# A whole chunk of 64 own tokens on every other core, and none on its neighbour

## What was changed

Cores 0, 2, 4 and 6 take a chunk of 64 own tokens each; cores 1, 3, 5 and 7 run the same program on zero tokens. On those, a constant `beyond` of 128 is added to the indices found in layers 0 and 1, which puts every expert index past the bounds given to the gathers, and rows past the bounds aren't moved. The 64 own tokens stand in two copies on the partitions, each with four heads, so layer 1 has 64 slots. Operands of bq, o1, pq1 and of layer 1's diagonals have 64 columns and fill two column halves of the array, in two banks of PSUM. Tokens ahead of the start of the sequence are now zeros instead of tokens from its end. The layer-1 attention bias goes through a buffer in memory (`bias1`) instead of four small selections on TensorE.

```diff
-OWN = T // CORES
+OWN = CHUNK
 COPIES = P // OWN
+WIDTH = D // COPIES
+JOBS = (0, None, 1, None, 2, None, 3, None)
 SLOTS = (PH * TOPK, PH * TOPK // COPIES)
...
+        def alternating(n, banks):
+            return [(g, copy_rows(g // len(banks)), banks[g % len(banks)]) for g in sorted(range(n), key=lambda g: g % len(banks))]
...
             for x in range(blocks):
-                for g in range(COPIES):
-                    last = nc.tensor.matmul(ps[quadrant(g), to, 0:n], operand(k0 + x), rows[:, x, g, :],
+                for g, part, bank in alternating(UNIT // (blocks * n), to):
+                    last = nc.tensor.matmul(ps[part, bank, 0:n], operand(k0 + x), rows[:, x, g, :],
...
-                nc.vector.tensor_copy(b["itf"][:, rows, :], b["it"][:, rows, :])
+                nc.vector.tensor_scalar(b["itf"][:, rows, :], b["it"][:, rows, :], beyond[:, 0:1], None, ALU.add)
...
                 g.indirect_dma_start(both(unit), None, rows,
-                                     bass.IndirectOffsetOnAxis(ap=peers[layer]["idx"][:, k:k + 1], axis=0)).then_inc(landing(unit), 16)
+                                     bass.IndirectOffsetOnAxis(ap=peers[layer]["idx"][:, k:k + 1], axis=0),
+                                     bounds_check=EXPERTS - 1, oob_is_err=False).then_inc(landing(unit), 16)
...
-                for q in range(QUARTERS):
-                    to, width = (ps[:, q, :], P) if layer == 0 else (ps[quadrant(q), V1_BANK, :], OWN)
+                to_parts = [(q, slice(0, P), q) for q in range(QUARTERS)] if layer == 0 else alternating(QUARTERS, V1_BANKS)
+                for q, part, bank in to_parts:
+                    to, width = ps[part, bank, :], (P, OWN)[layer]
...
-def of_core(core, x):
-
-    end = CHUNK * (core // 2 + 1)
+def of_core(job, x):
+
+    end = 0 if job is None else CHUNK * (job + 1)
...
-    tokens = np.roll(x, T - end, axis=0)
+    tokens = np.where(keys[:, None] >= 0, x[keys], np.float32(0))
...
+            "beyond": np.full((P, 1), NKEYS if job is None else 0, np.float32)}
```

More of the change, by code:

```diff
@@ L45 @@
 NKEYS = 128
+EXPERTS = NKEYS * NKEYS
 PH = 8
@@ L266, in build @@
         ratio = sb("ratio", [P, 3, 1])
-        mx1 = sb("mx1", [P, KVH, 2])
-        es1 = sb("es1", [P, KVH, 2])
-        den1 = sb("den1", [P, KVH, 2])
+        mx1 = sb("mx1", [P, KVH, 4])
+        es1 = sb("es1", [P, KVH, 4])
+        den1 = sb("den1", [P, KVH, 4])
         oT = g_row[:, 0:2 * NB].rearrange("p (k t) -> p k t", t=P)
@@ L309, in build @@
             xT = sb("xT", [P, 2 * 4, P], c=c)
-            g_last = sb("g_last", [P, NB], c=c)
+            g_last = sb("g_last", [P, WIDTH], c=c)
+            bias1 = sb("bias1", [P, 2, KVH, 2, P], c=c)
         with ExitStack() as c:
-            h_own = sb("h_own", [P, NB], c=c)
-            xs = sb("xs", [P, NB], c=c)
+            h_own = sb("h_own", [P, WIDTH], c=c)
             own_sum = sb("own_sum", [P, 1], c=c)
[L315 to L318, removed]
             with ExitStack() as c2:
+                kvT = sb("kvT", [P, KC, P], c=c2)
+            with ExitStack() as c2:
+                pq1T = sb("pq1T", [P, KC // COPIES, COPIES, OWN], c=c2)
+            s1 = sb("s1", [P, KVH, 2, 2, P], c=c)
+            with ExitStack() as c2:
+                piece1 = sb("piece1", [P, WIDTH], c=c2)
+            xs = sb("xs", [P, WIDTH], c=c)
+            with ExitStack() as c2:
+                with ExitStack() as c3:
+                    bqT = sb("bqT", [P, KC, OWN], c=c3)
+                o1T = sb("o1T", [P, KC, OWN], c=c2)
+                with ExitStack() as c3:
+                    squares1 = sb("squares1", [P, WIDTH], c=c3)
+                pT1 = sb("pT1", [P, 2, 2, 2, P], c=c2)
                 k1 = sb("k1", [P, KVH * HD], c=c2)
@@ L355, in build @@
         kT_zeroed, copies_in = sem("kT_zeroed"), sem("copies_in")
-        own_bias, bias1_ready = sem("own_bias"), sem("bias1_ready")
+        bias1_stored, bias1_in = [sem(f"bias1_stored{x}") for x in range(2)], sem("bias1_in")
         scored1, s1_min, p1_ready, p1_normed, p1_turned, pt1_ready, pv1_done, o1_op = map(
@@ L640, in piece_turn @@
             if i >= K1:
-                pe.wait_ge(bq_op, QUARTERS)
+                pe.wait_ge(kv_op, QUARTERS)
+            if i == Q1:
+                pe.wait_ge(own_ready, 1)
             bank = piece_bank(i)
-            for x in range(4):
+            for x in range(8 if i == Q1 else 4):
                 to, col = slice(x * P, (x + 1) * P), slice(x * P, (x + 1) * P)
@@ L652, in piece_turn @@
                 else:
-                    last = nc.tensor.transpose(ps[:, bank, to], piece1[:, col], ident[:, :])
+                    last = nc.tensor.transpose(ps[:, bank + x // 4, x % 4 * P:(x % 4 + 1) * P], piece1[:, col], ident[:, :])
             last.then_inc(qk_turned, 1)
@@ L676, in piece_out @@
             else:
-                ins = nc.scalar.activation(qT1[:, :, :, :].rearrange("p g x t -> p x g t"),
-                                           ps[:, bank, :].rearrange("p (x g t) -> p x g t", x=4, t=OWN), ACT.Copy, scale=gqk[:, 1:2])
+                heads = qT1[:, :, :, :].rearrange("p (g v) x t -> p v x g t", g=COPIES)
+                for v in range(KVH // COPIES):
+                    ins = nc.scalar.activation(heads[:, v], ps[:, bank + v, :].rearrange("p (x g t) -> p x g t", x=4, t=OWN),
+                                               ACT.Copy, scale=gqk[:, 1:2])
             ins.then_inc(qk_out, 1)
@@ L718, in weigh @@
             last.then_inc(pv_done, 1)
[L720 to L725, removed]
         def attend_pe(pe, slot):
@@ L860, in scores1_pe @@
                 pe.wait_ge(qk_out, Q1 + 1)
-                pe.wait_ge(own_ready, 1)
                 pe.wait_ge(evac, GROUP0["kv"] + 1)
[L863 to L866, removed]
+            for j in range(2):
+                for m in range(2):
+                    dims = slice(m * HD, (m + 1) * HD)
+                    last = nc.tensor.matmul(scores1(m, j, kvh), qT1[dims, kvh, 2 * j:2 * j + 2, :].rearrange("p x t -> p (x t)"),
+                                            kT1[dims, kvh, :], start=True, stop=True)
             last.then_inc(scored1, 1)
@@ L872, in least1_dve @@
                 v.wait_ge(scored1, KVH)
-                v.wait_ge(bias1_ready, KVH)
+                v.wait_ge(bias1_in, 16 * 4)
             for m in range(2):
-                last = nc.vector.tensor_tensor_reduce(
-                    out=s1[:, m, kvh, :], in0=scores1(m, kvh), in1=bias1[:, m, kvh, :], scale=-1.0, scalar=-LOWEST,
-                    op0=ALU.add, op1=ALU.min, accum_out=mx1[:, kvh, m:m + 1])
+                for j in range(2):
+                    last = nc.vector.tensor_tensor_reduce(
+                        out=s1[:, kvh, m, j, :], in0=scores1(m, j, kvh), in1=bias1[:, j, kvh, m, :], scale=-1.0, scalar=-LOWEST,
+                        op0=ALU.add, op1=ALU.min, accum_out=mx1[:, kvh, 2 * m + j:2 * m + j + 1])
             link(last)
@@ L883, in probs1_act @@
             a.wait_ge(s1_min, kvh + 1)
[L884 to L888, removed]
+            for x in range(4):
+                least, part = mx1[:, kvh, x:x + 1], s1[:, kvh, x // 2, x % 2, :]
+                nc.scalar.activation(es1[:, kvh, x:x + 1], sink[:, kvh, x:x + 1], ACT.Exp, bias=least)
+                last = nc.scalar.activation(part, part, ACT.Exp, bias=least, scale=-1.0, accum_out=den1[:, kvh, x:x + 1])
             last.then_inc(p1_ready, 1)
@@ L894, in norm1_dve @@
             link(nc.vector.reciprocal(den1[:, kvh, :], den1[:, kvh, :]))
-            part = s1[:, :, kvh, :]
-            nc.vector.tensor_tensor(part, part, den1[:, kvh, :].unsqueeze(2).to_broadcast([P, 2, P]), ALU.mult).then_inc(p1_normed, 1)
+            part = s1[:, kvh, :, :, :].rearrange("p m j t -> p (m j) t")
+            nc.vector.tensor_tensor(part, part, den1[:, kvh, :].unsqueeze(2).to_broadcast([P, 4, P]), ALU.mult).then_inc(p1_normed, 1)
         def turned1(kvh):
-            return ps[:, 5 + 2 * (kvh % 2), 0:2 * P]
+            return ps[:, 5 + 2 * (kvh % 2), :]
         def turn1_pe(pe, kvh):
             pe.wait_ge(p1_normed, kvh + 1)
-            for m in range(2):
-                last = nc.tensor.transpose(turned1(kvh)[:, m * P:(m + 1) * P], s1[:, m, kvh, :], ident[:, :])
+            for x in range(4):
+                last = nc.tensor.transpose(turned1(kvh)[:, x * P:(x + 1) * P], s1[:, kvh, x // 2, x % 2, :], ident[:, :])
             last.then_inc(p1_turned, 1)
@@ L908, in copy1_act @@
             a.wait_ge(p1_turned, kvh + 1)
-            nc.scalar.copy(pT1[:, :, kvh, :], turned1(kvh).rearrange("p (m t) -> p m t", m=2)).then_inc(pt1_ready, 1)
+            nc.scalar.copy(pT1[:, kvh % 2, :, :, :].rearrange("p m j t -> p (m j t)"), turned1(kvh)).then_inc(pt1_ready, 1)
         def weighed1(rows, kvh):
-            return ps[rows, 6 * (kvh % 2), 0:P]
+            return ps[rows, 4 + 2 * (kvh % 2), 0:2 * P]
         def weigh1_pe(pe, kvh):
@@ L971, in own_pe @@
```

(66 more changed lines are left out.)

65 lines of the change are left out of this document (32 added, 33 removed).

## What the kernel has to compute

```python
def peer(h, w_query, sub_keys, u, v):       # for each block of tokens
    q = (xt @ w_query).reshape(tokens, 8, 2, 128)
    sc = einsum('thpd,pnd->thpn', q, sub_keys)
    s_top, i_top = top_k(sc, 16)
    cand = s_top[:, :, 0, :, None] + s_top[:, :, 1, None, :]
    s_fin, j = top_k(cand.reshape(tokens, 8, 256), 16)
    experts = take_along_axis(cand_idx, j)   # 128 experts per token
    g = softmax(s_fin)
    a = gelu(einsum('thkd,td->thk', u[experts], xt))
    return einsum('thk,thkd->td', g * a, v[experts])

for layer in range(2):
    h = h + (diff_attention if layer == 0 else sliding_window_attention)(rms_norm(h), ...)
    h = h + peer(rms_norm(h), ...)
    if layer == 0: k_sh, v_sh = shared_kv(h, ...)
```

## Where the time went without the edit

| | |
|---|---|
| median of 3 runs | 1564.89 us |
| lowest, highest | 1563.61, 1586.07 us |
| the profiled execution's own time | 1575.16 us |
| its span | 1573.2 us (core 5, the slowest; all cores 1552.5 to 1573.2) |
| TensorE busy | 1095.1 us (70%) |
| VectorE busy | 744.7 us (47%) |
| ScalarE busy | 381.6 us (24%) |
| GpSimd busy | 248.8 us (16%) |
| DMA | 485.21 MB, mean 308 GB/s; gathers 343.70 MB, 64.7% of 16 engines' span |
| chain that ended last | DMA 57%, TensorE 24%, issue 10%, VectorE 4% |

### Profiler output for the unedited kernel

The page is one execution under the profiler, slowest core; times in us unless marked ns, Lnnn a source line. Parts: engine busy times, 40 slices in busy tenths (PEclk is TensorE's granted clock), DMA queues, the critical chain, the costliest instruction groups (busy, mean ns, idle before and its releaser), DMA issues.

```text
span 1573.2 us, 10604 instructions; the slowest of 8 cores (1552.5 to 1573.2 us)
## 1 busy us (share of the span) xinstructions
PE 1095.1 (70%) x3558; PEld 537.4 (34%) x3558; DVE 744.7 (47%) x1310; ACT 381.6 (24%) x766; POOL 248.8 (16%) x226
## 2 busy tenths in 40 slices
PE   4979999999877667776677676666765876623323
PEld 3757787655432222222222222222222421200000
DVE  4737777455855545445454334334333210264343
ACT  4637667353311111111111111111110120021010
POOL 2031110000221111111112212221110000113220
PEclk9989999999998998889988989999897975555555
DMA  9985675488799999999999999999999999899998
GB/s 278 294 254 185 205 234 191 162 273 280 263 332 337 340 338 337 338 340 339 337 337 341 337 341 340 339 342 337 342 340 338 338 332 338 290 329 343 342 342 291
DMA packets 46389, 485.21 MB, mean 308 GB/s; under 512 B 5792, under 2 KB 5968, under 8 KB 8064
## 3 DMA queue, kind: packets, MB, share of 16 engines
q0 software_dynamic: 26272, 343.70, 64.7%
q1 hardware_dynamic: 20064, 140.85, 26.9%
HBM read 483.48 MB, written 1.05 MB: 308 GB/s over the span
## 4 chain that ended last, share of the span: by engine, by line
DMA 57%; PE 24%; issue 10%; DVE 4%; ACT 2%; POOL 2%; another core or an unknown queue 1%; POOLq 0%; DVEq 0%; ACTq 0%
DMA raw<-in_uv,idx 32%; DMA wide_w<-in_uv,idx 17%; PE ps L1248 6%; PE ps L499 4%; PE ps L487 4%; PE ps L501 3%; PE ps L500 3%; DMA raw<-in_uv,lone 3%; DMA raw<-in_o 2%; DMA bias_sb<-bias_rows 1%; PE ps L940 1%; DMA bias_rows<-brow_sb 1%; DVE raw L1203 1%; DMA g_row<-in_g_ffn 1%
## 5 line engine op out<-in xcount | busy, mean ns | idle before, releaser
L1248 PE MATMUL ps<-raw,diag 128*128 128x512 f32 (+1 forms) x640 | 310.4, 771 | 207.9 <-ACT diag L1226 200.4
L1203 DVE CUSTOM_DVE_ANT_0 raw<-raw,xg 128x2048 f32<-128x2048 f32 x80 | 183.3, 2292 | 238.5 <-DMA raw<-in_uv,idx 237.8
L1248 PEld LDWEIGHTS ps<-raw,diag 128*128 128x128 f32 (+1 forms) x640 | 112.3, 207 | 403.1 <-ACT diag L1226 270.5
L1230 ACT ACTIVATE ga<-ua,rstd 128x1 f32<-128x1 f32 x160 | 47.1, 294 | 777.8 <-DVE ua L1203 777.8
L1248 PE MATMUL ps<-wide_h,diag 128*128 128x512 f32 (+1 forms) x320 | 151.4, 748 | 100.7 <-ACT diag L1226 90.2
L1248 PE MATMUL ps<-wide_w,diag 128*128 128x512 f32 (+1 forms) x320 | 150.0, 745 | 84.0 <-ACT diag L1226 84.0
L437 DVE TENSOR_TENSOR wlo<-raw,whi 128x1024 fp32r<-128x1024 f32 x128 | 160.2, 1254 | 89.8 <-ACT whi L430 89.2
L1182 POOL DMA_INDIRECT raw<-in_uv,idx x78 | 98.9, 1268 | 611.8 <-PE ps L1248 330.2
L499 PE MATMUL ps<-whi,hT 128*128 128x512 f32 x384 | 163.3, 425 | 14.2 <-DVE wlo L437 12.0
L430 ACT ACTIVATE whi<-raw 128x1024 fp32r<-128x1024 f32 x128 | 133.6, 1055 | 94.8 <-PE ps L501 89.3
L1203 DVE CUSTOM_DVE_ANT_0 wide_w<-wide_w,xg 128x2048 f32<-128x2048 f32 x40 | 91.7, 2292 | 134.6 <-DMA wide_w<-in_uv,idx 134.6
(11 more groups left out here) (243 smaller groups left out, 826.7 us busy)
## 6 DMA issues: line engine op xcount, KB each, us to landing
raw<-in_qkv SPq DMA_DIRECT2D x48, 1024.0 KB, 16.9
raw<-in_o SPq DMA_DIRECT2D x24, 1024.0 KB, 5.6
raw<-in_pq SPq DMA_DIRECT2D x24, 1024.0 KB, 10.5
raw<-in_bq SPq DMA_DIRECT2D x8, 1024.0 KB, 23.1
bias_sb<-bias_rows POOLq DMA_DIRECT2D x32, 128.0 KB, 11.2
raw<-in_kv SPq DMA_DIRECT2D x4, 1024.0 KB, 22.2
wide_w<-in_bq SPq DMA_DIRECT2D x4, 1024.0 KB, 32.7
wide_h<-in_bq SPq DMA_DIRECT2D x4, 1024.0 KB, 21.8
```

The costliest lines, as they stand in the source:

```text
L1203: nc.vector.tensor_tensor_reduce(out=rows, in0=rows, in1=xg[:, :], scale=1.0, scalar=0.0, op0=ALU.mult, op1=ALU.add, accum_out=b["ua"][:, ...
L1230: nc.scalar.activation(b["ga"][:, k:k + 1], b["ua"][:, k:k + 1], ACT.Gelu_apprx_tanh, scale=rstd[:, norm:norm + 1]).then_inc(gelu_done, 1)
L1248: last = nc.tensor.matmul(to, peers[layer]["diag"][:, k % DIAGS, 0:width], place(unit)[:, q * NB:(q + 1) * NB], start=(k == 0), stop=(k == ...
```

## A guess before measuring

The prediction took each core's memory stream to bound the kernel from about 430 us on: layer 0 ending near 1101 us, about 163 us between layers, 320 us of layer-1 gathers and 8 us of matmuls give 1592 us, range 1548 to 1645.

## On the chip

The edit cost 4.0% of the run time.

The changed kernel took 1629.44 us, median of 4 runs (1619.31 to 1644.48), against 1564.25 us for the kernel before on the same chip (1559.96 to 1586.07). The ratio is 1.0405, with a 95% interval of 1.0331 to 1.0478: slower by 4%. One of the four runs, 1644.48 us, was in the slow state of one die; it counts in the median but not in the ratio.

A forecast was written before the change was run, and what follows sets the result against it.

The forecast's parts named there:

- the last stage: From layer 1's first gather to the end: 134 MB at 420 GB/s take 320 us, and the last matmuls 8 us.
- the layer 0 part: Layer 0's gathers: unchanged up to 433 us, then 162 us beside the neighbour's weights and 507 us alone, ending near 1101 us.
- a lone rate of 420 GB/s: Rate of a working core while its neighbour is silent, from one stretch of core 5: 172 GB/s at a share of 0.41.
- the middle stage: From layer 0's end to layer 1's first gather: about 163 us instead of 141, with 64-column matmuls about doubled, weight wait shortened.
- Zero tokens on core 0: Named against the faster way: zero tokens on core 0 all pick the same rows; no separate size given.
- The lone rate was not 400: Case on the slow side: a lone gather rate of 400 GB/s would give about 1630 us; no chance of its own.
- The way to 1543 us: Strongest faster case: lone rate 435 GB/s, doubled matmuls hidden behind weights, middle stays 141 us; no chance of its own.

## Review

### Why the prediction was right in its direction and too low in its size

The prediction was 1592 us, within a range of 1548 to 1645, with slower by over 2% only a little likelier than no difference. The measured 1629 us lies in the range, 37 us above the forecast, and slower by 4% where 1.7% was forecast. In the profiled execution (a span of 1617.5 us on core 4, the slowest) the two stages up to the first gather of layer 1 ended 18 us earlier than forecast and the last stage took 43 us more; the median of the runs lies another 12 us above this span.

**The main cause of the outcome.** The change trades a faster stream for a doubled one, and the doubled one costs more. With 32 own tokens kept and only the odd cores made silent, so that half of the tokens are left out, the kernel took 1393.78 us, 166 us less than the 1559.43 us of the kernel before on that chip: that is all that silence gives. Putting 64 own tokens on the working core then costs 226 us in the traces of the slowest cores (spans of 1391.9 and 1617.5): 183 us in the gathers of layer 1, 38 us in the stage between the layers and 5 us before it. Of the 183 us, 160 are the 32 more slots themselves: where no DMA engine fell behind, the last stage took 327.5 us with 64 slots and 167.4 with 32 (67 MB at 428 GB/s are 157 us). The rest is a DMA engine that ended late, by more in the change than in the run with 32 slots. The 160 us of slots and the 166 us that silence gives almost cancel, so in these runs the two smaller terms decide the size of the loss: the wider matmuls, 36 to 38 us, and the late engine, 15 to 44 us on the four working cores. With half of the matmuls' columns left out the kernel was 0.9% slower than before; with the odd cores at work in place of the even ones, where three of the four have no late engine, it was 0.7% slower on one chip and 1.2% on another. Put as a ratio, a working core's bytes grew by a factor of 1.14 (485 to 555 MB) and its mean rate by only 1.11 (308 to 343 GB/s), though the peak rate grew by 1.26 (340 to 428): the peak holds only where the neighbour is silent and the core's own stream is busy, not in the first 430 us, not beside the neighbour's weights and not in the stage between the layers.

**Right: the layer 0 part, 13 us too long.** The prediction took a lone rate of 420 GB/s and put the end of layer 0 at 1101 us instead of 1223. Its mark of 1223 lies 10 us ahead of the first add of layer 0's result to the residual (1232.7 us before), so for that add it says about 1111 us. The trace has it at 1097.5 us, with 428 GB/s while the neighbour is silent and 343 while it loads its weights; 428 in place of 420 makes 9 us of the 13. With the neighbour gathering too, the same program fell back to 344 GB/s and took 1809.87 us, so the neighbour's silence is the cause of the rate. The Trainium skill says on its page "HBM Reference" (section Specifications (TRN2)) that the two cores of a domain share its bandwidth, about 358 GB/s each when both stream and about 425 for a core alone. The lone figure agrees with the 428 here; the shared one is 4 to 6% above the 338 to 344 GB/s of the gathers beside a busy neighbour.

That 420 came so close is in part luck. It was worked out from one stretch of 4 us, and two stretches shortly before it, read in the same way, say the opposite. Core 4, then core 5 of the kernel before (the last two numbers are the DMA share and GB/s):

```profile
276.00:280.00 4.00, 4.00 (x19) 3.30 (x18) 1.61 (x2) 1.70 (x3) 0.00 (x0) 1.00 0.39 166
280.00:284.00 4.00, 4.00 (x20) 3.04 (x19) 1.82 (x2) 1.06 (x2) 0.00 (x0) 1.00 0.54 182
...
276.00:280.00 4.00, 4.00 (x25) 2.79 (x24) 2.08 (x3) 1.37 (x2) 0.00 (x0) 1.00 0.72 260
280.00:284.00 4.00, 4.00 (x22) 3.21 (x20) 1.23 (x1) 2.40 (x4) 0.00 (x0) 1.00 0.02 6
```

Beside a busy neighbour core 4 moved 166 GB/s at a share of 0.39, which is 426 at full share, and beside a nearly idle one 182 at 0.54, which is 337. Stretches this short don't tell a lone rate from a shared one.

**Right in kind, 5 us too dear: the middle stage.** The prediction had 163 us from its mark to the first gather, 153 from the first add, because matmuls of 64 columns run two at a time instead of four. It took 148.5 us. The 14 units of bq went from 12.02 to 24.03 us, exactly double. With half the columns left out, the stage fell to 112.5 us; with four quadrants at the lone rate it took 110.5 us, 32 of them a wait for pq1's weights. So the wider matmuls cost 36 to 38 us, and they turned a stage bound by its loads into one bound by TensorE: the DMA share from 1200 to 1250 us was 0.38. The faster stream isn't needed for that. With both cores of a pair gathering at 344 GB/s, the stage took 153 to 170 us with the wide matmuls (153 at a granted clock of 0.89), without a wait for weights in the chain of the slowest core, against 130 to 134 us in the kernel before.

**Failed: the last stage, "134 MB at 420 take 320 us, and the last matmuls 8 us".** These 328 us hold where all 16 DMA engines of a core keep step: with the odd cores at work, cores 1, 3 and 5 took 327.2 to 327.6 us on two chips. The sum had nothing for an engine that falls behind. On the four working cores of the change the stage took 342.5 to 371.5 us, and the slowest core sets the time: 43 us more than forecast. On core 2 fifteen DMA engines were done at about 1558 us and the sixteenth worked until 1573; on core 4 the tail was longer, from 1584 to 1610 us, after a stretch from 1480 to 1570 us in which the whole stream sank to 333 GB/s on average. Worked out against 428 GB/s, the stretch cost about 20 us and the tail about 24, together the 44 us by which core 4 exceeds the 327.5 us (an estimate). The eight cores of the kernel before show no such tail. Why an engine falls behind stays open.

That the change came out slower, as forecast, is in part luck. With 328 us in place of 371.5, the measured stages of core 4 add up to 1574 us, level with the 1573.2 of the kernel before in its trace and within 1% of its median of 1564 us. Of the 27 us by which the forecast was slower, 18 came from the two stages ahead, which it had too long; the measured loss needed a term that the prediction did not have. On one further chip the change took 1617.05 us with the even cores at work (2.1% slower than before) and 1590.98 us with the odd ones (0.7%), of which core 7, the last to end, still had a late engine.

**The ways named against the forecast.** Zero tokens on core 0, which all pick the same rows, cost nothing that shows: core 0 ran layer 0's gathers at 428 GB/s like the others (and ended at 1593.2 us, before core 4). The lone rate was not 400 either. The way to 1543 us needed a lone rate of 435 GB/s and matmuls hidden behind the loads of the weights. The matmuls did not hide; with them halved the kernel took 1576.85 us.

### What to carry to other kernels

Where both cores of a pair are bound by gathers, moving work onto one of them pays only if the silence saves more than the moved work costs, stage by stage. A peak rate 1.26 times as high gave a mean 1.11 times as high here, against 1.14 times as many bytes. Fewer and wider column groups of TensorE have to be priced by themselves: here they bound their stage at 344 GB/s as well as at 428. And the end is set by the slowest DMA engine of the slowest core, not by the mean rate: with the same program, the last stage took 327 us on some cores and 371.5 on another. A rate read off in a stretch of a few microseconds is worth little until longer stretches agree with it.

### What the runs showed that was not expected

Working alone, the even and odd cores of a pair did not end alike. On one chip the even cores at work ended at 1589.6 to 1612.2 us, and the odd ones at 1570.6 to 1575.7 us, core 7 apart at 1589.1. The rate in the same stretch, core 2 with the even cores at work:

```profile
1300.00:1400.00 100.00, 50.59 (x128) 10.69 (x124) 50.58 (x100) 15.72 (x38) 17.77 (x16) 0.63 1.00 412
```

And core 1 with the odd cores at work:

```profile
1300.00:1400.00 100.00, 57.83 (x168) 12.69 (x168) 61.71 (x115) 18.76 (x47) 26.10 (x21) 0.77 1.00 427
```

Both streams are busy all the time, and the even core moves 412 GB/s instead of 427. The missing 15 GB/s are about half of one engine's 27 (428 over 16). What slows one engine of an even core for such stretches stays open. The traces show longer packets there (of the packets of 16 KB in these two stretches, the longest 3% took over 0.87 us on the even core and over 0.62 us on the odd one, at the same median of 0.61 us) and no other queue that would explain them, and no run here isolated it. That the kernel before has no such lag may be because an engine beside a streaming neighbour has some 20% of slack (340 against 428 GB/s); this is not shown. Nor do the runs say why core 7 lags like an even core, or why core 4 did not lag when it had 32 slots only (a last stage of 167.4 us, against 184.4 to 188.6 on the other even cores).

The silent cores also showed what a gather costs that moves nothing. From 450 to 800 us core 5 moved 1 GB/s at a DMA share of 0.02, with TensorE busy all the time. Over the whole span its gather instructions for `raw` on GpSimd took 2150 ns each on average, those of core 4 1198 ns.
